# Queries made in turned form for pairs of token tiles, in the projection of a latent-attention decoder step

## What was changed

- The query products swap their operands: a block of 128 weight columns is stationary, and the tokens of a group of tiles move. The decode tile comes first, with 8 columns, in a group with the first two prompt tiles (264 columns); the other 14 prompt tiles form seven pairs (256 columns). The queries come out turned, with no transposes.
- A group's queries are made in two halves of four heads, 36 matmuls for rotary and absorbed columns each (for a pair: two blocks rotary, four absorbed, six matmuls each), one half in each step from step 5 to step 20, into a ring of four PSUM banks. ScalarE copies the absorbed ones straight into the store's buffer.
- The rotation is done on rows: the rotary weight columns are laid out so that first and second halves of four heads fill 128 partitions each, with a table `turn` from the host.
- A second copy of x, turned on the host, is loaded; the eight transposes of h go. TensorE instead spreads the reciprocal norm of a tile over 128 columns (`spread`), and VectorE multiplies the turned x with it and g_pre in eight operations.
- All steps are written out without a loop, and the order of work in each step differs.
- The stored layout of the queries, and the reads of it in `load_q` and the decode part, follow.

```diff
+TILES = (NT - 1,) + tuple(range(PT))
+WIDTHS = (NDEC,) + PT * (P,)
+GROUPS_Q = ((0, 1, 2),) + tuple((n, n + 1) for n in range(3, NT, 2))
+GROUP_OF = {n: k for k, members in enumerate(GROUPS_Q) for n in members}
+OFFSET = {n: sum(WIDTHS[a] for a in members if a < n) for members in GROUPS_Q for n in members}
+NQ = tuple(sum(WIDTHS[n] for n in members) for members in GROUPS_Q)
+WIDE_Q = max(NQ)
+RING = 4
...
+def query_parts():
+    parts, at = [], 0
+    for k in range(len(GROUPS_Q)):
+        per_bank = 512 // NQ[k]
+        for half in range(2):
+            for heads in [None] + [tuple(range(a, a + per_bank)) for a in range(0, HG, per_bank)]:
+                count = 2 if heads is None else len(heads)
+                first = QROPE // 2 * half if heads is None else QROPE + R * (HG * half + heads[0])
+                blocks = [(first + P * n, (at + n // per_bank) % RING, n % per_bank * NQ[k]) for n in range(count)]
+                at += -(-count // per_bank)
+                part = Part(k, half, heads, blocks)
+                part.banks = sorted({bank for _, bank, _ in blocks})
+                parts.append(part)
+    ropes, copies, last = 0, 0, {}
+    for n, part in enumerate(parts):
+        part.number = n
+        if part.heads is None:
+            ropes += 1
+        else:
+            copies += 1
+        part.count = ropes if part.heads is None else copies
+        part.freed_by = [last[bank] for bank in part.banks if bank in last]
+        for bank in part.banks:
+            last[bank] = part
+    return parts
...
-        ps = [ctx.enter_context(nc.psum_tensor(f"a_ps{n}", [P, 512], f32)) for n in range(8)]
-        ps_x, ps_lat, ps_norm, ps_q = ps[0:2], ps[2], ps[3], ps[4:7]
+        ps_r, ps_lat, ps_norm = [ctx.enter_context(nc.psum_tensor(f"a_ps{n}", [P, 512], f32)) for n in range(3)]
+        ps_q = [ctx.enter_context(nc.psum_tensor(f"a_psq{n}", [P, 512], f32)) for n in range(RING)]
...
-        h = sb("h", [P, D])
+        xt = sb("xt", [P, 2, KD, P])
-        qabs = sb("qabs", [P, ABS])
-        qrot = sb("qrot", [P, NH, ROPE])
+        turn = sb("turn", [P, 2, 2, WIDE_Q])
...
+        def halves(i):
+            return [(k, a) for k, members in enumerate(GROUPS_Q) for a in range(2) if members[-1] + 3 + a == i]
+        LAST_STEP = NT + 3
...
+            def load_xt(n):
+                sp.dma_start(xt[:, n % 2, :, :], io["x_t"][TILES[n], :, :, :]).then_inc(xt_in[n % 2], 16)
+            def load_turn(k):
+                sp.dma_start(turn[:, k % 2, :, 0:NQ[k]], io["turn"][k, :, :, 0:NQ[k]]).then_inc(turn_in[k % 2], 16)
...
+                for k, a in halves(i):
+                    sp.wait_ge(qout_d, rotated[k, a].count)
+                    sp.wait_ge(qout_a, copied[k, a][-1].count)
+                    for n in GROUPS_Q[k]:
+                        sp.dma_start(io["q"][TILES[n], :, a, :, 0:WIDTHS[n]],
+                                     qout[:, a, :, OFFSET[n]:OFFSET[n] + WIDTHS[n]]).then_inc(q_out[a], 16)
+                    if a == 1 and k + 2 < len(GROUPS_Q):
+                        load_turn(k + 2)
...
+            def x_norm(n):
+                pool.wait_ge(x_sq, n + 1)
+                wait(pool, spread_ok, n)
+                pool.tensor_scalar(x_var, x_ss, 1.0 / D, EPS, ALU.mult, ALU.add).then_inc(var_ok, 1)
+                pool.wait_ge(var_ok, n + 1)
+                pool.tensor_tensor(x_rinv, x_var, half[:, 0:1], ALU.pow).then_inc(x_rinv_ok, 1)
...
+                if i + 1 < NT:
+                    x_norm(i + 1)
+            for u in range(2):
+                query_low(pool, keep, u)
...
+            def square(n):
+                act.wait_ge(x_in, 16 * n + 16)
+                wait(act, x_rinv_ok, n)
+                act.activation(x[:, n % 2, :], x[:, n % 2, :], ACT.Square, accum_out=x_ss).then_inc(x_sq, 1)
+                if n + 1 < NT:
+                    if n >= 1:
+                        act.wait_ge(x_sq, n)
+                    at = TILES[n + 1] * P
+                    act.dma_start(x[:, (n + 1) % 2, :], io["x"][at:at + P, :]).then_inc(x_in, 16)
...
+            square(1)
+            for i in range(1, LAST_STEP + 1):
+                if i <= NT:
...
                     act.activation(lat[:, :], ps_lat[:, 0:LAT], ACT.Copy).then_inc(lat_sb, 1)
-                    wait(act, lat_sb, n + 1)
+                    act.wait_ge(lat_sb, n + 1)
                     act.activation(junk[:, 0:QR], lat[:, 0:QR], ACT.Square, accum_out=l_ss[:, 0:1]).then_inc(lat_sq, 1)
                     act.activation(junk[:, QR:K0], lat[:, C0:K0], ACT.Square, accum_out=l_ss[:, 1:2]).then_inc(lat_sq, 1)
...
+                    act.wait_ge(nt_ok, m + 1)
+                    if m == 0:
+                        act.wait_ge(const_in, CONSTS)
+                    if k >= 2:
+                        act.wait_ge(q_ok, in_half[k - 2, 1][-1].number + 1)
+                    for c in range(KQ):
+                        high = act.activation(qt[:, k % 2, 0, c, at:at + width], ps_norm[:, c * P:c * P + width],
+                                              ACT.Copy, scale=gq[:, c:c + 1])
+                    high.then_inc(nt_hi, 1)
+                    act.activation(kt[:, TILES[m], 0:2, :], ps_norm[:, QR:512].rearrange("p (b t) -> p b t", b=2),
+                                   ACT.Copy).then_inc(nt_hi, 1)
...
+                    act.wait_ge(rinv_ok, n + 1)
                     wait(act, nt_ok, n)
                     act.activation(norm[:, 0:QR], lat[:, 0:QR], ACT.Copy, scale=l_rinv[:, 0:1]).then_inc(qn_ok, 1)
-                if mid:
-                    wait(act, qt_ok, 3 * m - 1)
-                    for a in range(2):
-                        wait(act, q_ok, 3 * m + 1 + a)
-                        act.activation(qabs[:, 512 * a:512 * a + 512], ps_q[a][:, :], ACT.Copy).then_inc(qabs_ok, 1)
-            steps(act, step, columns, prepare, ahead=ahead)
+                if i == LAST_STEP:
+                    for u in range(2):
+                        query_high(act, keep, u)
+                for k, a in halves(i):
+                    wait(act, q_out[a], stores(k))
+                    for part in copied[k, a]:
+                        act.wait_ge(q_ok, part.number + 1)
+                        bank, heads, width = part.banks[0], part.heads, NQ[k]
+                        act.activation(qout[:, a, heads[0]:heads[-1] + 1, 0:width],
+                                       ps_q[bank][:, 0:len(heads) * width].rearrange("p (h t) -> p h t", h=len(heads)),
+                                       ACT.Copy).then_inc(qout_a, 1)
+                if i + 1 < NT:
+                    square(i + 1)
...
+            def tokens(n):
+                dve.wait_ge(spread_ok, n + 1)
+                dve.wait_ge(xt_in[n % 2], 16 * (n // 2 + 1))
+                wait(dve, h_out, 16 * n)
+                wait(dve, ht_ok, n)
+                for k in range(KD):
+                    h = dve.scalar_tensor_tensor(out=hf[:, k, :], in0=xt[:, n % 2, k, :], scalar=gpre[:, k:k + 1],
+                                                 in1=ps_r[:, 0:P], op0=ALU.mult, op1=ALU.mult)
+                h.then_inc(h_ok, 1)
+                dve.wait_ge(h_ok, n + 1)
+                wait(dve, lat_ok, n)
+                dve.tensor_copy(ht[:, 0, :, :], hf[:, :, :]).then_inc(ht_hi, 1)
+                dve.wait_ge(ht_hi, n + 1)
+                split(dve, ht[:, 1, :, :], hf[:, :, :], ht[:, 0, :, :]).then_inc(ht_ok, 1)
...
+                for k, a in halves(i):
+                    part, width = rotated[k, a], NQ[k]
+                    dve.wait_ge(q_ok, part.number + 1)
+                    dve.wait_ge(turn_in[k % 2], 16 * (k // 2 + 1))
+                    wait(dve, qout_d, part.count - 1)
+                    if len(part.banks) == 1:
+                        both = ps_q[part.banks[0]][:, 0:2 * width].rearrange("p (x t) -> p x t", x=2)
+                        dve.tensor_tensor(qcos[:, :, 0:width], both,
+                                          turn[:, k % 2, 0:1, 0:width].to_broadcast([P, 2, width]), ALU.mult)
+                        dve.tensor_tensor(qsin[:, :, 0:width], both,
+                                          turn[:, k % 2, 1:2, 0:width].to_broadcast([P, 2, width]),
+                                          ALU.mult).then_inc(qcos_ok, 1)
+                    else:
+                        for n, bank in enumerate(part.banks):
+                            dve.tensor_tensor(qcos[:, n, 0:width], ps_q[bank][:, 0:width], turn[:, k % 2, 0, 0:width],
+                                              ALU.mult)
+                            last = dve.tensor_tensor(qsin[:, n, 0:width], ps_q[bank][:, 0:width],
+                                                     turn[:, k % 2, 1, 0:width], ALU.mult)
+                        last.then_inc(qcos_ok, 1)
+                    dve.wait_ge(qcos_ok, part.count)
+                    wait(dve, q_out[a], stores(k))
```

(210 more changed lines are left out.)

238 lines of the change are left out of this document (54 added, 184 removed).

## The program it belongs to

```python
h = rmsnorm(x, g_pre)                       # x: tokens x 1024
z = h @ w_in                                # q_lat 256, kv_lat 128, k_r 64, and the rest
q = (rmsnorm(q_lat, g_q) @ w_uq).reshape(b, L, 8, 128 + 64)
q_nope = q[..., :128]
q_r = rope(q[..., 128:], pos)               # x1*cos - x2*sin, x2*cos + x1*sin, halves of 32
q_abs = jnp.einsum('bshn,rhn->bshr', q_nope, w_uk)
ckv_new = rmsnorm(kv_lat, g_kv)
kr_new = rope(k_r, pos)
```

## Where the time went without the edit

| | |
|---|---|
| median of 3 runs | 2246.03 us (2244.46 to 2247.4) |
| the profiled execution, its own time | 2245.05 us |
| span of the profile | 2243.3 us |
| TensorE matmul busy (PE) | 2154.3 us, 96% |
| TensorE weight load busy (PEld) | 1989.9 us, 89% |
| VectorE (DVE), ScalarE (ACT), GpSimd (POOL) busy | 1294.8, 1010.7, 355.6 us |
| projection, latent products (448 columns), PE busy | 90.2 us in 408 matmuls |
| mean granted TensorE clock | 0.984 |

### Its profile

How to read it: one execution, slowest core, us unless ns; L and a number is a source line. 1 busy time by engine, 2 the same in 40 slices (tenths; PEclk the granted TensorE clock), 3 DMA queues, 4 the chain that set the end, 5 groups by cost and what they waited for, 6 DMA issues and landing times.

```text
span 2243.3 us, 32505 instructions
## 1 busy us (share of the span) xinstructions
PE 2154.3 (96%) x11994; PEld 1989.9 (89%) x11994; DVE 1294.8 (58%) x2646; ACT 1010.7 (45%) x1797; POOL 355.6 (16%) x496
## 2 busy tenths in 40 slices
PE   6999789999999999799999999999999999999997
PEld 6888668888888888579999999999999999999997
DVE  5565468788877778345534464446444564446434
ACT  5555545555555555344333443344333433344233
POOL 2333311110011010105000410014000510032000
PEclk9999799999999999899999999999999999999999
DMA  5454422111110021443444345344534344333532
GB/s 197 156 167 149 130 66 57 43 35 37 29 29 24 19 74 45 147 136 122 153 147 136 120 135 174 112 143 134 177 119 143 119 141 160 128 113 126 174 122 69
DMA packets 131001, 252.80 MB, mean 113 GB/s; under 512 B 17898, under 2 KB 80882, under 8 KB 129702
## 3 DMA queue, kind: packets, MB, share of 16 engines
q1 hardware_dynamic: 109214, 221.05, 30.2%
q10 hardware_dynamic: 19344, 17.30, 2.8%
q0 software_dynamic: 2304, 12.58, 1.5%
HBM read 208.34 MB, written 42.79 MB: 112 GB/s over the span
## 4 chain that ended last, share of the span: by engine, by line
PE 53%; POOL 1%; DVE 1%; issue 0%; ACT 0%; POOLq 0%; DVEq 0%; ACTq 0%
PE d_ps L120 53%; PE d_ps L1825 1%; POOL d_win L1668 1%; DVE d_y L1727 0%; DVE d_y L1745 0%; POOL d_fstat L1649 0%; POOL d_fstat L1646 0%; POOL d_t L1680 0%; ACT d_zs L1626 0%; POOL d_t L1679 0%; DVE d_y L1729 0%; POOL d_win L1673 0%; DVE d_y L1810 0%; DVE d_wuv L82 0%; POOLq L1363 0%
## 5 line engine op out<-in xcount | busy, mean ns | idle before, releaser
L120 PE MATMUL d_ps<-d_ht,d_wr 128*128 128x412 f32 x3840 | 738.5, 351 | 1.7 <-PEq L1063 1.7
L120 PEld LDWEIGHTS d_ps<-d_ht,d_wr 128*128 128x128 f32 x3840 | 720.1, 189 | 5.3 <-issue 1.8
L82 DVE TENSOR_TENSOR d_wr<-d_ws,d_wr 128x1024 fp32r<-128x1024 f32 x260 | 320.7, 1234 | 562.7 <-ACT d_wr L1002 562.7
L1002 ACT ACTIVATE d_wr<-d_ws 128x1024 fp32r<-128x1024 f32 x260 | 275.3, 1059 | 611.7 <-PE d_ps L120 601.6
L911 PE MATMUL b_ps<-kt,k_qs 128*128 128x512 f32 (+3 forms) x1600 | 346.4, 374 | 10.3 <-POOL k_qs L82 6.1
L911 PEld LDWEIGHTS b_ps<-kt,k_qs 128*128 128x128 f32 x1600 | 282.2, 195 | 62.6 <-POOL k_qs L82 9.7
L930 PE MATMUL b_ps<-b_pt,kv 128*128 128x512 f32 x816 | 231.2, 414 | 7.4 <-DVE b_pt L82 7.4
L812 ACT ACTIVATE b_p<-b_p,b_bias 128x1024 f32<-128x1024 f32 (+7 forms) x192 | 171.7, 896 | 105.3 <-DVE b_low L873 102.5
L82 DVE TENSOR_TENSOR b_pt<-b_ps,b_pt 128x512 fp32r<-128x512 f32 x272 | 181.9, 688 | 61.9 <-ACT b_pt L819 60.6
L819 ACT ACTIVATE b_pt<-b_ps 128x512 fp32r<-128x512 f32 x272 | 157.0, 597 | 121.6 <-PE b_ps L930 65.8
L120 PE MATMUL d_ps<-d_mrg,d_wr 128*128 128x412 f32 x960 | 189.8, 353 | 0.0
(11 more groups left out here) (194 smaller groups left out, 2141.7 us busy)
## 6 DMA issues: line engine op xcount, KB each, us to landing
d_ws<-in_w SPq DMA_DIRECT2D x260, 512.0 KB, 3.5
out_q<-a_qout SPq DMA_DIRECT2D x17, 768.0 KB, 3.3
a_x<-in_x ACTq DMA_DIRECT2D x17, 512.0 KB, 3.7
out_ht<-a_hf SPq DMA_DIRECT2D x17, 512.0 KB, 4.2
d_hf<-out_ht SPq DMA_DIRECT2D x20, 412.0 KB, 3.6
d_olf<-out_olat SPq DMA_DIRECT2D x40, 206.0 KB, 3.0
k_qf<-out_q SPq DMA_DIRECT2D x32, 256.0 KB, 2.7
k_qf<-out_q SPq DMA_DIRECT2D x128, 64.0 KB, 2.6
```

The lines of the kernel that those rows point to most:

```text
L82: return e.tensor_tensor(low, source, high.bitcast(f32), ALU.subtract)
L120: mm = pe.matmul(out, stationary(a, k), moving(b, k), start=first and k == 0 and a + b == 0, stop=last and k == depth - 1 and a == 1)
L1002: act.activation(ahead["wr"][k % 2][:, 0, :, :], ahead["ws"][k % 4][:, :, :], ACT.Copy).then_inc(ahead["w_hi"], 1)
```

## Measured

The kernel now needs 2.3% more time.

The changed kernel takes 2296.61 us (median of 4 runs, 2295.53 to 2299.38) against 2245.9 us for the kernel before: 2.3% slower, ratio 1.023, 95% interval 1.0217 to 1.0243.

The account below looks back on a forecast made before the run. The prediction took TensorE to bound the projection, with each step's spread waiting for the square: 20 to 25 us more at full clock, plus 18 us for lower clock, gave 2288 us, range 2256 to 2330.

Parts of the forecast that it names:

- The saving in TensorE's work: Projection: 20 transposes a tile go, one spread comes; TensorE alone needs 10.9 us a tile, 1.4 us less than before.
- The chain through the square: Projection steps 5 to 15: copy, square and GpSimd's operations idle TensorE 3.0 us; 13.9 us a tile, 18 us more in all.
- about 5 us in each of three early steps: First four steps, without query matmuls: the chain from latent product to next square idles TensorE about 5 us in three.
- the prediction's case for the other side: Projection: square ready before query matmuls end, so 1.4 us a tile and the decode share stand; about 2218 us; faster 0.11.
- The clock term: Projection: idle TensorE lowers the granted clock (0.50 when busy 2.32 of 4.00 us); 18 us added for such stretches.
- the prediction's two terms: Projection: 20 to 25 us more at full clock, plus 18 us for stretches at the lower clock.
- The 10 us that the prediction gave back for the decode tile and the drained tail: Projection: the small decode tile and the drained tail return some 10 us, within the full-clock sum of 20 to 25 us.

## Looking back

### Why the prediction was right on the direction and short on the cause

**The main cause.** The changed kernel is 50.7 us slower (2296.61 against 2245.9 us) because the order in which its straight text issues work ties the projection's step to two rings of nearly the same length, and TensorE, idle in each step, then runs at a lower clock. In the first ring the next spread waits for the square of x, which ScalarE issues behind the copies of the step's queries. In the second VectorE can't write the next h before the last one is stored, and SyncE issues that store behind the query, latent and key stores of the step before. As changed, a step takes 15.1 us (124.45 to 245.03 us, eight steps). With the square of x issued first in the step, the kernel took 2289.19 us (15.5 us a step); with the store of h issued first, 2285.09 us (14.4 us a step); with both, 2219.05 us (9.7 us a step), beside 2243.13 us for the kernel before. Neither move alone shortens the step much, because the other ring still holds it; both together take about 75 us off and leave the turned queries 24 us faster than the kernel before.

**The saving in TensorE's work was foreseen, and undersized.** The prediction reckoned 0.14 us for a matmul of 256 columns and 10.9 us of TensorE work a step, against 12.3 us before, a saving of 1.4 us. The trace has 0.125 us (58.2 us in 466 matmuls) and, where nothing else holds the step, 9.71 us, a saving of 2.6 us. For 512 columns it was 0.247 us before. The Trainium skill, "TensorE: Matmul & The Clock Gate", section "Back-to-back issue gap", gives 262 cycles for 256 columns and 518 for 512, for a matmul by itself at full clock. The trace agrees with it in the ratio: half the columns take about half the time. At 2.4 GHz those cycles are 0.109 and 0.216 us, an estimate from that page, and the 0.125 and 0.247 us measured here are both longer; the measured times stand.

**The chain through the square was foreseen and is real.** The prediction named copy, square and GpSimd's two operations as 3.0 us of idle TensorE in each step with queries, and about 5 us in each of three early steps. The trace has 2.4 to 3.6 us and three times 5.3 us; of the 68.0 us in all, 17.1 us are two waits at the very start. Its length for the step, 13.9 us, was too long at full clock: with the store of h out of the way and the clock kept up, the step was 12.78 us. The chain in it was 3.0 us, as predicted; TensorE's work was what had been put too high.

**The step that failed: this chain was taken for the only limit.** The prediction did not see that `hf` has one buffer and that its store is queued behind the query, latent and key stores of the step before, the first of which waits for VectorE's rotation. In the kernel before the stores come in the same sequence, but no wait there ends with the store of h; in the kernel after VectorE waits 115.7 us for it, and stores of h follow each other 15.0 to 16.6 us apart. The same two moves refute the prediction's case for the other side: it gave about 2218 us if only the square were ready in time. With the square first the kernel took 2289.19 us; 2219.05 us needed the store as well. The Trainium skill, "Perfetto Trace Analysis", section "Optimization Strategy", says to find the gaps of the engine that one is optimizing for, and the semaphore that it waits on there. Here the trace agrees only half: the gaps of TensorE name the square in 68.0 us of waits and the store in none, with 4.3 us on VectorE's split behind it, and the store ring shows in VectorE's waits and in the spacing of SyncE's issues.

**The clock term was right in kind, and its size shows only with the other ring out.** The prediction added 18 us for a lower granted clock to 20 to 25 us for the idle time. In the kernel after the clock is 0.86 up to the first score matmul, where it was 0.99; it changes between its two levels, 1.2 and 2.4 GHz (0.50 from 126 to 128 us, 1.00 from 130 to 138 us), and the same latent matmuls are busy for 28.7 us longer. What that is worth was measured with the store of h first: filling the idle time with unread transposes raised the clock from 0.83 to 1.00 and took 23 us off. In the changed kernel as it stands the store ring absorbs most of it: the same filling gave a ratio of 1.0209 against 1.023, with intervals that touch.

**Why the number came out near, and partly by luck.** With the store of h first, so without the ring that the prediction missed, the kernel was 42.0 us slower than before (2285.09 against 2243.13 us), and the prediction's two terms sum to 38 to 43 us. Each was off: at full clock the kernel was 16.5 us slower (2262.01 against 2245.54 us) and not 20 to 25 us, and the clock cost 23 us and not 18 us. The missed ring adds only the rest, about 11 us, because it is hardly longer than the first ring at its lower clock. The 10 us that the prediction gave back for the decode tile and the drained tail were not measured by themselves.

**A smaller part.** Between the last query matmul and the first score matmul TensorE waits 7.1 us; the wait just before the first score matmul was 1.7 us in the kernel before. What ends last ahead of it in the timeline is GpSimd's preparation of the first attention queries, back to back from 286.13 to 291.51 us, behind ScalarE's part of it, which waited until 284.84 us for their load. In the kernel before the same work ended at 238.04 us, while TensorE still had transposes to do until 236.72 us. This was read from the traces and not tried by itself. The two waits of 7.7 us in all in the group of 264 columns, where a half needs six banks of a ring of four, were not tried either.

### What to carry to other kernels

When a software pipeline is written out and its order is changed, follow every engine's issue order once round a step and add up each ring that closes over it, the DMA issues and single buffers as well as the engine that looks bound. If two rings are about equally long, mending one shows almost nothing (6 and 11 us here) and proves nothing against it; try both together (75 us). Idle gaps of about 2.8 us in each step also cost clock here (0.83 in place of 1.00), so time a chain at the clock it will leave behind.

### What the runs showed of the hardware that was not expected

Useless work made a kernel faster. With TensorE busy for 38.96 of 52.00 us, in gaps of about 2.8 us in each 14 to 15 us, the granted clock averaged 0.83 with the store of h issued first; with 16 transposes of 1.9 us in all put into each gap, leaving 1.1 us, it stayed at 1.00, and the kernel went from 2285.09 to 2262.01 us.
